# An RWKV scan in which the scores of a head pair form one 128x128 stationary and DVE applies the mask of a level

**Profile.** The page is one execution under the profiler, slowest core; times in us unless marked ns, Lnnn a source line. Parts: engine busy times, 40 slices in busy tenths (PEclk is TensorE's granted clock), DMA queues, the critical chain, the costliest instruction groups (busy, mean ns, idle before and its releaser), DMA issues. The chain is left out here.

```text
span 1016.5 us, 16486 instructions; the slowest of 8 cores (998.8 to 1016.5 us)
## 1 busy us (share of the span) xinstructions
PE 713.5 (70%) x6694; PEld 426.3 (42%) x6694; DVE 517.1 (51%) x1054; ACT 260.8 (26%) x579; POOL 346.7 (34%) x370
## 2 busy tenths in 40 slices
PE   5869877587989956477777867867864086565664
PEld 2258665363453333366666656655322021111111
DVE  1496677426524568755456545532235953433343
ACT  1543331112203467232233222313221110001111
POOL 0214543100001333634444314411001578776630
PEclk9879988797979987578888567765877599999898
DMA  8954655325103600000000000004971899999992
GB/s 241 307 166 145 207 180 193 104 83 181 41 1 125 199 32 0 1 3 3 3 3 3 3 2 3 2 2 137 329 260 35 285 319 324 324 324 330 313 329 84
DMA packets 38297, 142.89 MB, mean 141 GB/s; under 512 B 6536, under 2 KB 8072, under 8 KB 35280
## 3 DMA queue, kind: packets, MB, share of 16 engines
q1 hardware_dynamic: 19792, 74.74, 22.6%
q0 software_dynamic: 18432, 67.12, 20.2%
HBM read 141.57 MB, written 0.26 MB: 140 GB/s over the span
## 5 line engine op out<-in xcount | busy, mean ns | idle before, releaser
L2682 PE MATMUL ps_y<-v_rows,weighted_token_of 128*64 128x512 f32 x256 | 127.2, 630 | 103.7 <-DMA v_rows<-in_v,slot_expert 62.1
L2637 DVE SCALAR_TENSOR_TENSOR u_rows<-u_rows,h_rows 128x1024 f32<-128x1024 f32 x64 | 78.0, 1228 | 103.6 <-DMA u_rows<-in_u,slot_expert 103.3
L2682 PEld LDWEIGHTS ps_y<-v_rows,weighted_token_of 128*64 128x64 f32 x256 | 32.2, 143 | 198.2 <-issue 149.3
L1212 POOL TENSOR_TENSOR lm<-lt,rwkv_masks 128x256 f32<-128x256 f32 x85 | 58.9, 726 | 141.0 <-ACT lt L1241 140.8
L2628 POOL DMA_INDIRECT u_rows<-in_u,slot_expert x64 | 65.9, 1030 | 92.7 <-DVE slot_expert L2570 66.2
L2628 POOL DMA_INDIRECT v_rows<-in_v,slot_expert x64 | 74.1, 1157 | 37.0 <-PE ps_y L2682 27.5
L631 DVE SCALAR_TENSOR_TENSOR vM<-vM,silu_x 128x1024 f32<-128x1024 f32 x32 | 51.5, 1624 | 31.6 <-DMA vM<-in_ada_rows 31.4
L1289 PE MATMUL ps_rs<-ti,lm 64*64 64x64 f32 x1088 | 50.8, 241 | 19.2 <-issue 14.2
L1253 ACT ACTIVATE xd<-ps_rs 128x256 f32<-128x256 f32 x85 | 32.5, 384 | 104.1 <-PE ps_rs L1289 79.5
L299 POOL TENSOR_TENSOR win_lo<-win_ring,win_hi 128x1024 fp32r<-128x1024 f32 x9 | 23.6, 2624 | 97.8 <-ACT win_hi L342 97.8
L1523 DVE TENSOR_TENSOR ti<-ti,ps_rs 128x256 f32<-128x256 f32 x68 | 27.3, 402 | 55.6 <-PE ps_rs L1289 55.5
(11 more groups left out here) (485 smaller groups left out, 1493.7 us busy)
## 6 DMA issues: line engine op xcount, KB each, us to landing
vM<-in_ada_rows SPq DMA_DIRECT2D x32, 512.0 KB, 4.6
wide_ring<-in_w_wide SPq DMA_DIRECT2D x8, 2048.0 KB, 17.2
gate_w<-in_w_wide SPq DMA_DIRECT2D x10, 1024.0 KB, 5.1
win_ring<-in_w_rw SPq DMA_DIRECT2D x14, 512.0 KB, 5.6
fX<-in_ada_w SPq DMA_DIRECT2D x2, 2048.0 KB, 14.6
x_slots<-in_x_slots SPq DMA_DIRECT2D x1, 2048.0 KB, 17.9
h_f<-in_ada_w SPq DMA_DIRECT2D x1, 2048.0 KB, 24.5
ada_row<-in_ada_rows SPq DMA_DIRECT2D x4, 512.0 KB, 20.7
```

Source lines behind the costliest of these rows:

```text
L1212: level_s[g].mark(g_.tensor_tensor(lm[g][:, n], lt[g][:], mask(1 - lanes[g][i].z, M_OFF + n, [P, PAIRS, C]), ALU.mult))
L2637: v.scalar_tensor_tensor(out=u[:, s % RU], in0=u[:, s % RU], scalar=1.0, in1=b.h2_rows[:], op0=ALU.mult, op1=ALU.mult, accum_out=dots[:, s ...
L2682: mm = pe.matmul(ps_y[k][0:TO, :], lhs[:, s // GROUP % 2, s % GROUP], vv[:, s % RV, k * (D // 2):(k + 1) * (D // 2)], start=(s == 0), stop ...
```

**Timings so far.**

- median of 3 runs (lowest, highest): 1024.01 us (1023.42, 1027.32)
- profiled execution, its span: 1018.24 us, 1016.5 us
- spans of the 8 cores: 998.8 to 1016.5 us
- busy share of the span: PE 70%, PEld 42%, DVE 51%, ACT 26%, POOL 34%
- scan, first and last start of POOL's masked copies: 421.7 us, 676.8 us
- masked copies `lm` on POOL: 85 of 726 ns, 58.9 us
- copies `xd` on ACT: 85 of 384 ns, 32.5 us
- granted TensorE clock at 570 to 600 us, as a share of 2.4 GHz: 0.67

**Task.**

```python
def step(S, inp):
    k_t, v_t, w_t, kk_t, a_t = inp[:5]
    s_kk = jnp.einsum("...vk,...k->...v", S, kk_t)
    S = S * w_t[..., None, :] - s_kk[..., :, None] * (kk_t * a_t)[..., None, :] + v_t[..., :, None] * k_t[..., None, :]
    if need_out:
        return S, jnp.einsum("...vk,...k->...v", S, inp[5])
    return S, None
S, out = lax.scan(step, S0, xs)
```

**Change tried.** The scores are no longer masked by POOL. ACT writes them in two halves into `lt`, which holds for each pair a 128x128 matrix with the two heads' 64x64 blocks on its diagonal and zeros, set once, elsewhere. For the levels 2 to 16 the off product is four matmuls per lane in the source (eight before), each with such a 128x128 stationary and 64 moving columns. DVE takes the product out of PSUM and multiplies it by the level's mask; it did no part of that before. The last level keeps its small products, takes its scores from `lt`, and ACT's copy puts in the factor 0.5 that was in the masks. DVE's reciprocal of lane 0 for the next turn now stands after the first level's masked copies, that of lane 1 after the last level.

```diff
...
         pr, ginv = each("pr", [P, PAIRS, RW]), each("ginv", [P, PAIRS, C])
-        pd, qs, ks, vs, lt, mt = (each(n, [P, PAIRS, C]) for n in ("pd", "qs", "ks", "vs", "lt", "mt"))
+        pd, qs, ks, vs, mt = (each(n, [P, PAIRS, C]) for n in ("pd", "qs", "ks", "vs", "mt"))
         qt, kt, ti, td, xd = (each(n, [P, PAIRS, C]) for n in ("qt", "kt", "ti", "td", "xd"))
         at, bt, vv, ro = (each(n, [P, PAIRS, C]) for n in ("at", "bt", "vv", "ro"))
         rr, uu, tm = (each(n, [P, PAIRS, C]) for n in ("rr", "uu", "tm"))
-        lm = each("lm", [P, len(LEVELS), PAIRS, C])
+        lt = each("lt", [P, PAIRS, 2, C])
 
...
         dve_s = steps("dve", lambda u: ["tt_m", "td", "ti"] + ["bt"] * u.out + ["mt"] + ["at"] * u.out
-                      + [x + str(s) for s in LEVELS[:-1] for x in ("ti", "td")] + ["td_half", "td_end"]
+                      + [x + str(s) for s in LEVELS[:-1] for x in ("x", "ti", "td")] + ["td_half", "td_end"]
                       + ["share"] * bool(u.boundary) + ["s1", "s2"] * (not u.out) + ["share"] * (u.boundary == 0) + ["run", "fwd"] * (u.boundary is not None))
-        act_s = steps("act", lambda u: ["lt", "qt", "kt", "v"] + [f"x{s}" for s in LEVELS] + ["r", "u"] + ["out"] * u.out)
+        act_s = steps("act", lambda u: ["lt0", "lt1", "qt", "kt", "v"] + [f"x{LEVELS[-1]}"] + ["r", "u"] + ["out"] * u.out)
         prep_s = steps("prep", lambda u: ["p"] + ["rho"] * u.out + ["kf", "q", "k"])
-        level_s = steps("level", lambda u: [f"m{s}" for s in LEVELS])
         gi_s = steps("gi", lambda u: ["gi"])
...
                 prep_s[g].start(g_)
-                level_s[g].start(g_)
             for g in range(2):
                 prepare(0, g)
             for i in range(n_turns):
-                for n in range(len(LEVELS)):
-                    for g in at_work(i):
-                        act_s[g].wait(g_, i, "lt")
-                        level_s[g].mark(g_.tensor_tensor(lm[g][:, n], lt[g][:],
-                                                         mask(1 - lanes[g][i].z, M_OFF + n, [P, PAIRS, C]), ALU.mult))
                 for g in at_work(i + 1):
...
             for i in range(n_turns):
+                if i == 0:
+                    act.wait_ge(state_in, 5)
                 for g in at_work(i):
 
                     dve_s[g].wait(act, i, "bt" if lanes[g][i].out else "tt_m")
                     pe_s[g].wait(act, i, "Q")
-                    act_s[g].mark(act.activation(quad(lt[g]), wide(g, 0, KEY), ACT.Copy))
+                    for h in range(2):
+                        r = slice(h * C, (h + 1) * C)
+                        act_s[g].mark(act.activation(lt[g][r].rearrange("p (b m) h x -> p b m h x", b=2)[:, :, :, h],
+                                                     wide(g, 0, KEY)[r], ACT.Copy))
                     act_s[g].mark(act.activation(quad(qt[g]), turned_bank(g, 0), ACT.Copy, scale=-0.5))
...
                     act_s[g].mark(act.activation(vv[g][:], bank(g, 0, 1), ACT.Copy))
-                for s in LEVELS:
-                    for g in at_work(i):
-                        pe_s[g].wait(act, i, f"X{s}")
-                        act_s[g].mark(act.activation(xd[g][:], bank(g, 1, 0), ACT.Copy))
+                for g in at_work(i):
+                    pe_s[g].wait(act, i, f"X{LEVELS[last]}")
+                    act_s[g].mark(act.activation(xd[g][:], bank(g, 1, 0), ACT.Copy, scale=0.5))
                 for g in at_work(i + 1):
...
 
+            def each_pair(g, k, half, stationary, moving):
+
+                for m in range(PAIRS):
+                    mm = pe.matmul(psw[g][k][:, half, m * C:(m + 1) * C], stationary[:, m].rearrange("p h x -> p (h x)"),
+                                   moving[:, m, :], start=True, stop=True)
+                return mm
+
             def turned_scores(g, k, buf):
...
                         (p, c), (q, d) = half_of(h, z), half_of(h, 1 - z)
-                        mm = pe.matmul(psw[g][1][q, 0, m * C + c.start:m * C + c.stop], lm[g][p, last, m, d], ti[g][p, m, c],
+                        mm = pe.matmul(psw[g][1][q, 0, m * C + c.start:m * C + c.stop], lt[g][p, m, p.start // C, d], ti[g][p, m, c],
                                        start=True, stop=True)
...
 
-            pe.wait_ge(state_in, 3)
+            pe.wait_ge(state_in, 5)
             for i in range(n_turns):
...
                 def off_product(n, g):
-                    level_s[g].wait(pe, i, f"m{LEVELS[n]}")
                     if n == 0:
-
+                        act_s[g].wait(pe, i, "lt1")
                         act_s[g].wait(pe, i, "kt")
                     dve_s[g].wait(pe, i, f"ti{LEVELS[n - 1]}" if n else "at" if lanes[g][i].out else "mt")
                     pe.sem_inc(turn, 1)
-                    pe_s[g].mark(each_head(g, 1, 0, lm[g][:, n], ti[g]) if n < last else last_off(i, g))
+                    pe_s[g].mark(each_pair(g, 1, 0, lt[g], ti[g]) if n < last else last_off(i, g))
 
                 def on_product(n, g):
-                    act_s[g].wait(pe, i, f"x{LEVELS[n]}")
+                    (act_s if n == last else dve_s)[g].wait(pe, i, f"x{LEVELS[n]}")
                     dve_s[g].wait(pe, i, f"td{LEVELS[n - 1]}" if n else "td")
...
                 inverse(0, g)
-            for st in (run[1], back, fwd):
+            for st in (run[1], back, fwd, *lt):
                 v.memset(st[:], 0.0).then_inc(state_in, 1)
-            v.wait_ge(state_in, 3)
+            v.wait_ge(state_in, 5)
             for i in range(n_turns):
...
                         dve_s[g].mark(v.tensor_tensor(quad(at[g]), wide(g, 1, RHO), mask(u.z, M_INCL, four), ALU.mult))
-                for g in at_work(i + 1):
-                    inverse(i + 1, g)
-
-                for s in LEVELS[:-1]:
+                for n, s in enumerate(LEVELS[:-1]):
+                    for g in both:
+                        pe_s[g].wait(v, i, f"X{s}")
+                        dve_s[g].mark(v.tensor_tensor(xd[g][:], bank(g, 1, 0), mask(lanes[g][i].z, M_OFF + n, small), ALU.mult))
+                    if n == 0 and 0 in at_work(i + 1):
+                        inverse(i + 1, 0)
                     for g in both:
...
                         dve_s[g].mark(v.tensor_tensor(td[g][p, :, d], td[g][p, :, d], bank(g, 1, 1)[p, :, d], ALU.subtract))
+                if 1 in at_work(i + 1):
+                    inverse(i + 1, 1)
                 for g in both:
```

**Predicted.** The prediction took a closed chain of PE, ACT and DVE to bound the level loop. It summed 8.9 (chain) + 3 (wide product) - 3 (pauses) = 9 us lost, took 7, and forecast 1031 us, range 1013 to 1046.

**Outcome.** The edit cost 3.6% of the run time.

The changed kernel takes 1059.64 us (median of 4 runs, 1056.21 to 1065.30) beside 1023.71 us for the kernel before in the same comparison. The ratio is 1.0365 with a 95% interval of 1.0293 to 1.0437: slower, and far outside the predicted range.

What follows compares the result with a forecast made beforehand.

Steps and rivals of the forecast that it cites:

- The wide product: PE's off product: half the instructions, each filling the whole array; 3 us lost, in the first level and a less busy PE.
- The chain through DVE: Level loop: masked copy on in-order DVE makes the period 2.86 us, 0.37 more; 8.9 us lost over eight two-lane turns.
- The pauses of PE: Scan: PE pauses that nothing shown ends; if they follow the instruction count, an eighth fewer gives perhaps 3 us back.
- the faster case: Scan: most PE pauses vanish, some 20 us against 12 lost, time 1016 us; chance 0.22 of faster by over 0.5%.
- POOL's masked copies and the moved reciprocals: Level loop: POOL's copies are ready early, so removing them saves nothing directly; the moved reciprocals fit into idle time.

**Why the prediction was wrong.**

The direction was right, the size was not: 1031 us was forecast, at most 1046, and it is 1059.6 (ratio 1.0365).

The main cause is the time that PE needs to load a 128x128 stationary, in the off product (the scores times the inverse so far). At full clock a wide instruction takes 0.116 us (16 in 1.86 us), at half clock 0.218 us (16 in 3.49). The small 64x64 instructions that it replaced come at 0.57 / 16 = 0.036 us at full clock, at half clock 1.81 / 32 = 0.057. Half as many instructions at three to four times the price make the off product of a lane (one of the two chunks in work) 0.93 us instead of 0.57 at full clock, and that of the two lanes 3.49 us instead of 1.81 at half. Cutting each wide product in two, with 32 moved columns instead of 64, left the price at 0.119 and 0.216 us, so it goes with the load and not with the moved columns.

The Trainium skill, in "TensorE: Matmul & The Clock Gate", section LDWEIGHTS (loading the stationary operand), gives a load as the number of its columns divided by 1.2, in ns; by that rule 128 columns are an estimated 107 ns, and the 116 ns measured at full clock agree nearly. At half clock the 218 ns measured are twice that, and there the measurement decides. "TensorEngine Tiling (Array Packing)" of the Trainium skill, section Key Properties, says that different tiles can load and multiply in parallel; the 0.036 us of a small instruction at full clock, below the 53 ns that the same rule makes of 64 columns as an estimate, agrees with that.

**The wide product: the term that failed.** The forecast allowed 3 us for it: the instructions are halved, but each fills the whole array. It even took 2 us off its sum because the wide product might be shorter. It had counted the instructions and priced none. Putting back the small blocks alone took the ratio to the kernel before from 1.0365 to 1.0160, about 21 us (give or take 11 by the intervals). With the copies on ACT and no level mask, the same step took it from 1.0367 to 1.0047, about 33 us (give or take 5). In the traces, small blocks alone shorten the eight two-lane turns from 275.9 to 255.4 us as the mean of the eight cores, so the term of 3 us measures 20.5 (28.4 with the copies on ACT). Of the 20.5, 15.6 lie before the first level's subtraction, a stretch of which the forecast spoke only in passing. There PE's program has both lanes' off products and two more products ahead of the first on product (the transposed inverse times the copied off product).

Part of this is the clock itself: in the fourth turn of the slowest core before, PE ran that stretch at 1.00 (5.5 us from the first transposition to the first subtraction), in the fourth after at 0.50 (9.9 us). In the sixth turn, where it ran at 0.50 in both, the same distance grew from 7.15 to 9.03 us. How much of the 20.5 us is the clock and how much the loads was not separated.

**The chain through DVE: the mechanism and the size were right, but it was not the limit.** The forecast said that a closed chain of PE, ACT and DVE sets the time of a level, and that moving the copy to DVE makes it 2.86 us from one subtraction to the next, 0.37 more than before. With the small blocks put back and DVE's masked copy kept, the gap is 2.85 to 2.87 us, the kernel takes 1032.3 us, and the ratio is 1.016. With the copies on ACT as well it is 2.54 us and 1.005. Between these two kernels the gaps sum to 77.2 and 70.0 us (mean of the eight cores): 7.2 us for the chain, where the forecast had 8.9. In the changed kernel, however, PE's two products filled 3.09 of a gap of 3.22 us. The on product stood behind lane 1's wide loads although its operand was ready, and taking the copy off DVE, with the wide stationaries left in and no level mask applied, gave 1058.8 us, no gain. The forecast added the wide product to the chain as a small extra; in fact PE's own work became the longer period and covered the chain.

**The pauses of PE: right in sign, small beside the rest.** The forecast gave 3 us back if these pauses follow the number of instructions. As the mean of the eight cores, the pauses of over 1 us that nothing shown ended fell from 17.5 (35.7 us) to 15.5 (30.4 us), about the eighth by which the instructions fell. They did not vanish, as the faster case needed, and 5 us could not pay for the loads. The number of instructions alone does not set them, though: with each wide product cut in two, the off products have as many instructions as before, and a core had 3.9 pauses (8.0 us).

**POOL's masked copies and the moved reciprocals: together worth little, as forecast.** With both parts undone and no level mask applied, POOL's copies still gone and the reciprocals still moved, the kernel takes 1.0047 times the time before (1.0009 to 1.0085). Neither was tried alone.

**What to carry to other kernels.**

Price a matmul with few moved columns by the load of its stationary: in this kernel, two 64x64 blocks on the diagonal of a 128x128 stationary replace two instructions by one, but that one took 0.116 us where the small ones came at 0.036 us each. When two engines' chains each give a period, the longer one counts, so work out PE's own sum of loads at both clock levels before pricing a chain through another engine. A cost covered by a longer one shows only when that one is taken away, so undo the parts one at a time and then together.

**What was not expected of the hardware.**

The number of moved columns made no difference between 32 and 64: 0.119 and 0.116 us a wide instruction near full clock, 0.216 and 0.218 at half.

PE's clock also stayed low while PE was never idle. In a stretch of 16.50 us of the kernel with wide stationaries and copies on ACT, with PE busy for all 16.50 and loads for 15.79, the granted clock was 0.50, and the gaps between subtractions were 5.51 instead of 3.19 us. Ahead of it, from 576.60 to 580.00, PE had been busy for 1.76 of 3.40 us, and there the clock fell. The kernel with twice the wide loads spent most of its levels at 0.50. In the kernel before, whose small blocks kept PE busy for 4.59 of 5.00 us in its level loop, that stretch was granted 1.00:

```profile
582.90:587.90 5.00, 4.59 (x128) 4.16 (x128) 3.25 (x9) 1.54 (x4) 3.89 (x6) 1.00 0.00 0
```

The pauses of PE of over 1 us that nothing shown ends have a fixed place. With PE's loads and matmuls counted from the start of the program, all 141 of them in the eight cores before and all 124 after stand at the same place in a block of 256 instructions, to within one. A transfer of code goes with nearly all of them (136 and 119): a DMA packet of kind "instruction" of 16,384 bytes that starts in the pause or up to 2 us ahead of it. In one such pause of the kernel before, from 588.6 to 591.7 us in its slowest core, it is the only DMA packet of the core (queue, kind: packets, MB, share of 16 engines):

```profile
q8 instruction: 1, 0.02, 2.5%
```

Most likely PE waits there for its next block of code. No run tested that. Not every block brings a pause, and the slowest kernel, with twice the wide loads, has the fewest.
